# Four heads of a 16-row attention tile as 64 rows of one step

## The chip, the cores and the metric

The kernel runs on one core of one Trainium2 chip. The metric is device time in microseconds (us), from launch to the end of the program; less is better. TensorE is called PE below (PEld its weight loads), VectorE DVE, ScalarE ACT, GpSimd POOL, SyncE SP.

## The reference, cut to what matters

One layer of a hybrid decoder. After an RMSNorm and one input projection, a pool branch and an attention branch are computed, gated, and projected out. The attention branch is the one that the change touches. A prompt of 16 + 1024 = 1040 rows attends to itself; for every row an indexer has chosen up to 256 keys; eight query heads share two key heads (four query heads each), and head h is penalised by a slope times the distance:

```
s = q . k * HEAD_DIM ** -0.5
s = s - slope[h] * (t - key)          # slope[h] = 2 ** -(h + 1), h = 0..7
p = softmax(where(chosen, s, -inf))   # over the 1040 keys
o = p @ v                             # then * silu(z_attn)
```

Eight decode samples are attended to afterwards, with paged caches, in code of their own.

## The kernel before, in words

Every engine runs a list of instructions in the order written, and waits on counters (semaphores). The stages in order of time: input norm and projection, indexer and top-k beside it, more projection with the pool branch, prompt attention (about 1209 to 1408 us from the span's start), sample attention, output projection.

**Units and steps.** The 1040 prompt rows are 9 tiles of 128 rows; the last, tile 8, has 16 rows (`TAIL`). Attention goes through the tiles from 8 down to 0 (`ATILES`), and each tile through its two key heads g: the 18 units of `AUNITS` (L539), so that units 0 and 1 are the 16-row tile and units 2 and 3 the 128-row tile 7. A unit has four steps, one for each query head r, so there are `NHEAD` = 72 steps (L540). Step k is worked on by all engines in turn:

- PE, `scores(k)` (L1699): the scores of one head, query rows x keys, as three products in split precision (`qh`x`akh`, `qh`x`akl`, `ql`x`akh`), each in pieces of up to 512 keys, into one of two PSUM regions (`score_bank`). It waits until DVE has read step k-2 (`abias`), for the last 16 keys of the 1040 until DVE has read step k-1, and at the first step of a tile for that tile's `ql` (`aq_lo`).
- DVE, loop at L1373: adds the distances (`dist_of(i)`) to the scores, writes the sum to `prob` and takes its maximum (L1383, counter `abias`), multiplies the maximum by minus the slope (L1386, `amax`), then `normalize` of step k-2: the reciprocal of its row sum (L1351), and for even r also the product (L1357). After that come, where due, `query_rest` (L1330: `ql` of the next tile, at r = 2 of a tile's second unit) and `gate` (L1359: output times gate of the unit three back, at r = 0; it waits for all that unit's value products, `pv_mm`).
- ACT, loop at L1012, in this order: copies of turned blocks (L1021), where due `query_parts` (L997: `qh` of the next tile), the exponential of step k-1 (L1033, it waits for `amax`), and for odd r the product with the reciprocal of step k-2 (L1041, it waits for `inverse`).

`prob` has `NPROB` = 3 buffers (L54), one for each of three successive units. At the first step of a unit u >= 3, DVE waits until PE has turned all blocks of unit u-3 (`p_turned`).

**The back half.** A step's probabilities are used `LAG` = 7 steps later (`back_blocks`, L543): at k = 7 and on, a quarter of the unit's key blocks in each step (`quarter`). For each block of 128 keys PE turns the four heads' probabilities (four transposes, L1752) into one of two PSUM banks, ACT copies them to `pts` (L1021), and PE multiplies values with them (`weighted`, L1722 and L1732). PE issues the product of a block after the transposes of the next one; the product of a step's last block comes after the scores of the next step. For the 16-row tile the four heads' transposes of a block give 4 x 16 = 64 columns.

**Around it.** Distances are made by DVE before attention (L1320 to L1324), from `spos`, which nothing reads afterwards. SP loads the queries of a tile (`load_q`, L693), the gates (`load_z`, L702), and stores outputs as they are gated. Its loads of `qin` for the first two tiles wait for the last projection, and the first `load_z` for the last two projection blocks to be stored.

Of the kernel before, what the change touches and what calls it, by code (L numbers as in the profile page):

```python
# [13 lines left out]
F32 = mybir.dt.float32  # L14
# [62 lines left out]
def banks(width):  # L77
# [4 lines left out]

K_ID, K_TQ, K_ESEL, K_ONEB, K_SLOPE, K_CINV, K_STATE, K_S = np.cumsum(
    [0, 128, NTILE, 64, 8, 1, 4 * 16, 4 * 8]).tolist()
K_ALL = K_S + L


def constants():
    c = np.zeros((128, K_ALL), np.float32)
    p = np.arange(128)  # L90
    c[:, K_ID:K_ID + 128] = np.eye(128)
    c[:, K_S:K_S + L] = np.arange(L)[None]
    for i in range(NTILE):
        c[:, K_TQ + i] = -(128 * i + p)
    c[32:40, K_TQ + NTILE - 1] = -PAST
    for b in range(NSAMP):
        c[32 + b, K_ESEL + 8 * b:K_ESEL + 8 * b + 8] = 1
        c[16 * b:16 * b + 16, K_ONEB + b] = 1
    c[:, K_SLOPE] = 2.0 ** -(p % 8 + 1)
    for g in range(4):  # L100
        w = 2 << g
        c[:, K_CINV + 16 * g:K_CINV + 16 * g + 16] = 1 / np.minimum(np.arange(16) + 1, w)
        for b in range(NSAMP):
            c[15 * b + 16 - w:15 * b + 15, K_STATE + 8 * g + b] = 1
    return c


def build(nc, io):
# [19 lines left out]
    with ExitStack() as top:  # L128
# [82 lines left out]
        with ExitStack() as c1:  # L211
# [40 lines left out]
        for name in ("cst_in", "g_in", "x_in0", "x_in1", "x_in2", "x_sq", "x_rms", "x_sqrt", "x_scaled", "x_scaled_rest",  # L252
# [333 lines left out]
        def _(sp):  # L586
# [231 lines left out]
        def _(act):  # L818
# [178 lines left out]
            def query_parts(s):  # L997

                act.wait_ge(S[f"aq_in{s % 2}"], 16 * (s // 2 + 1))
                if s >= 2:  # L1000
                    act.wait_ge(S["aqk"], 8 * (s - 1))
                c = cols_of(ATILES[s])
                nc.scalar.activation(qh[:, s % 2, :, 0:c], qin[:, s % 2, :, 0:c], ACT.Copy).then_inc(S["aq_hi"], 1)

# [7 lines left out]
            for k in range(NHEAD + LAG):  # L1012

                for v, j in back_blocks(k):
# [8 lines left out]
                    t += 1  # L1023
                if k < NHEAD and k % (4 * KVH) == 4 * KVH - 3 and k // (4 * KVH) + 1 < NTILE:
                    query_parts(k // (4 * KVH) + 1)

                if 1 <= k <= NHEAD:
                    u, r = divmod(k - 1, 4)
                    n, w = rows_of(AUNITS[u][0]), keys_of(AUNITS[u][0])
                    act.wait_ge(S["amax"], k)  # L1030
                    x = prob[0:n, u % NPROB, r, 0:w]
                    h = 4 * AUNITS[u][1] + r
                    nc.scalar.activation(x, x, ACT.Exp, bias=ast[0:n, 0, u % NPROB, r:r + 1], scale=slope(h),  # L1033
                                         accum_out=ast[0:n, 1, u % NPROB, r:r + 1]).then_inc(S["aexp"], 1)

                if k % 2 and 3 <= k < NHEAD + 2:
                    u, r = divmod(k - 2, 4)
                    n, w = rows_of(AUNITS[u][0]), keys_of(AUNITS[u][0])
                    act.wait_ge(S["inverse"], (k - 1) // 2)
                    x = prob[0:n, u % NPROB, r, 0:w]  # L1040
                    nc.scalar.activation(x, x, ACT.Copy, scale=ast[0:n, 2, u % NPROB, r:r + 1]).then_inc(S["normed1"], 1)  # L1041
# [111 lines left out]
        def _(dve):  # L1153
# [163 lines left out]
            for t in TOPK_TILES:  # L1317
                n = 128 if t < NTILE - 1 else 40
                x = score_of(t)[0:n, :]
                chain(nc.vector.tensor_scalar(x, x, (NEG_TAKEN + NEG_MASK) / 2, NEG_BIAS, ALU.is_gt, ALU.mult))  # L1320
                chain(nc.vector.scalar_tensor_tensor(out=x, in0=x, scalar=cst[0:n, K_TQ + t:K_TQ + t + 1],
                                                     in1=spos[0:n, 0:keys_of(t)], op0=ALU.add, op1=ALU.add))
            for t in range(FIRST_TOPK):
# [6 lines left out]
            def query_rest(s):  # L1330

                dve.wait_ge(S["aq_hi"], s + 1)
                c = cols_of(ATILES[s])
                nc.vector.tensor_tensor(ql[:, s % 2, :, 0:c], qin[:, s % 2, :, 0:c],
                                        qh[:, s % 2, :, 0:c].bitcast(F32), ALU.subtract).then_inc(S["aq_lo"], 1)

# [10 lines left out]
            def normalize(u, r):  # L1347
                i, g = AUNITS[u]
                n, w = rows_of(i), keys_of(i)
                dve.wait_ge(S["aexp"], 4 * u + r + 1)  # L1350
                inverse = nc.vector.reciprocal(ast[0:n, 2, u % NPROB, r:r + 1], ast[0:n, 1, u % NPROB, r:r + 1])  # L1351
# [20 lines left out]

            for k in range(NHEAD):  # L1373
                u, r = divmod(k, 4)
                i, g = AUNITS[u]
                n, w = rows_of(i), keys_of(i)
                dve.wait_ge(S["aqk"], k + 1)
                if u >= NPROB and r == 0:
# [3 lines left out]
                peak = ast[0:n, 0, u % NPROB, r:r + 1]  # L1382
                nc.vector.tensor_tensor_reduce(x, dist_of(i)[0:n, :], psf[0:n, o:o + w], 1.0, NEG_TAKEN, ALU.add,  # L1383
                                               ALU.max, peak).then_inc(S["abias"], 1)
                dve.wait_ge(S["abias"], k + 1)
                nc.vector.tensor_scalar(peak, peak, -slope(4 * g + r), None, ALU.mult).then_inc(S["amax"], 1)  # L1386
                if k >= 2:
                    normalize(*divmod(k - 2, 4))
                if g == KVH - 1 and r == 2 and u // KVH + 1 < NTILE:
                    query_rest(u // KVH + 1)  # L1390
# [130 lines left out]
        def _(pe):  # L1521
# [177 lines left out]
            def scores(k):  # L1699

                u, r = divmod(k, 4)
                i, g = AUNITS[u]
                n, w = rows_of(i), keys_of(i)
                if g == 0 and r == 0:
# [8 lines left out]
                for part in ([x for x in pieces if x not in rest], rest):  # L1713
                    if part is rest and rest and k:
                        pe.wait_ge(S["abias"], k)
                    for q, m in ((qh, akh), (qh, akl), (ql, akh)):
                        for c, cw in part:
                            last = nc.tensor.matmul(psf[0:n, o + c:o + c + cw], q[:, qbuf(u), 4 * g + r, 0:n],  # L1718
                                                    m[:, g, c:c + cw], start=m is akh and q is qh, stop=q is ql)
                last.then_inc(S["aqk"], 1)  # L1720

            def weighted(t, v, j):  # L1722
# [7 lines left out]
                if j == 0 and v == 1:  # L1730
                    pe.wait_ge(S["abias"], 4 * KVH)
                nc.tensor.matmul(ps[:, out_bank(v), 0:4 * n], kvtok[0:kn, j, 256 + 128 * g:256 + 128 * g + 128],  # L1732
# [3 lines left out]
            for k in range(NHEAD + LAG):  # L1736
# [5 lines left out]
                for v, j in back_blocks(k):  # L1742
# [237 lines left out]
```

## Time and profile before

| | |
|---|---|
| median of 3 runs | 1909.57 us (1908.47 to 1912.28) |
| profiled execution | 1913.45 us, its span 1911.8 us |
| mean granted PE clock | 0.981 of 2.4 GHz |
| busy, PE / PEld / DVE / ACT / POOL | 95% / 86% / 51% / 31% / 12% |
| DMA | 200.04 MB, mean 105 GB/s |

The profile is of one execution. Times in it are microseconds from the span's start. Idle time of an engine is put down to what released it; a busy PE is not PE at its peak.

### The profile page before, as it was taken

How to read it: one execution, taken by the hardware profiler on the slowest of the kernel's cores; microseconds unless marked ns; L12 is line 12 of the kernel's file. 1: busy time of each engine (PE TensorE's matmuls, PEld its weight loads, DVE VectorE, ACT ScalarE, POOL GpSimd, SP SyncE). 2: the span in 40 equal slices, each digit the busy share in tenths (PEclk: the TensorE clock that was granted, in tenths of full speed). 3: DMA queues.
4: the chain of work that ended last, by engine and by line, in shares of the span. 5: the costliest groups of instructions: out<-in, count | busy, mean ns of one | idle time of the engine just before them, and what ended most of it. 6: DMA issues, size and time to landing. Idle time of an engine off the chain costs nothing.

```text
span 1911.8 us, 26779 instructions
## 1 busy us (share of the span) xinstructions
PE 1810.8 (95%) x10630; PEld 1645.3 (86%) x10630; DVE 977.9 (51%) x1579; ACT 594.1 (31%) x880; POOL 236.3 (12%) x236
## 2 busy tenths in 40 slices
PE   5999999998999999999999999899988899999996
PEld 4899889977999999999999999566554599999996
DVE  7511277767876665656565656654532321212365
ACT  6311255551111211111111111666643312212343
POOL 5200000012000003031332510200022000000020
PEclk8999999999999989999999999999999999999998
DMA  7132332213322223232324231523357452122485
GB/s 237 48 106 91 83 88 68 58 54 83 98 80 67 66 69 116 68 128 72 124 67 140 68 112 45 158 64 100 94 169 230 157 155 67 56 67 66 134 243 191
DMA packets 252273, 200.04 MB, mean 105 GB/s; under 512 B 24912, under 2 KB 233416, under 8 KB 249479
## 3 DMA queue, kind: packets, MB, share of 16 engines
q1 hardware_dynamic: 236273, 146.07, 26.9%
q10 hardware_dynamic: 10590, 38.79, 5.4%
q0 software_dynamic: 5312, 13.83, 2.2%
q8 instruction: 67, 1.10, 0.2%
q14 instruction: 31, 0.25, 0.0%
HBM read 156.20 MB, written 42.90 MB: 104 GB/s over the span
## 4 chain that ended last, share of the span: by engine, by line
PE 84%; DVE 6%; ACT 4%; DMA 2%; issue 2%; SPq 2%; POOL 0%; ACTq 0%; DVEq 0%; POOLq 0%
PE ps L365 48%; PE ps L1859 18%; PE ps L1595 4%; PE ps L1732 4%; PE ps L1718 2%; PE ps L1792 2%; PE ps L1821 2%; ACT pts L1021 1%; PE ps L1752 1%; PE ps L1667 1%; PE ps L1842 1%; PE ps L1781 1%; DVE wlo L335 1%; DMA orow<-mix_scratch 1%; DVE alo L1169 1%
## 5 line engine op out<-in xcount | busy, mean ns | idle before, releaser
L335 DVE TENSOR_TENSOR wlo<-wraw,whi 128x1024 fp32r<-128x1024 f32 x152 | 195.5, 1287 | 633.8 <-ACT whi L326 633.5
L365 PE MATMUL ps<-ahi,whi 128*128 128x344 f32 (+3 forms) x1984 | 443.8, 327 | 5.9 <-ACT stage L526 3.2
L365 PE MATMUL ps<-ahi,wlo 128*128 128x344 f32 (+3 forms) x1984 | 439.1, 325 | 0.0
L365 PE MATMUL ps<-alo,whi 128*128 128x344 f32 (+3 forms) x1984 | 437.9, 324 | 0.0
L365 PEld LDWEIGHTS ps<-ahi,whi 128*128 128x128 f32 x1984 | 339.8, 190 | 11.4 <-ACT stage L526 4.5
L365 PEld LDWEIGHTS ps<-alo,whi 128*128 128x128 f32 x1984 | 340.4, 189 | 0.0
L365 PEld LDWEIGHTS ps<-ahi,wlo 128*128 128x128 f32 x1984 | 339.4, 189 | 0.0
L1859 PE MATMUL ps<-oparts,whi 128*128 128x376 f32 (+1 forms) x1536 | 322.9, 324 | 6.5 <-DVE oparts L1410 6.5
L326 ACT ACTIVATE whi<-wraw 128x1024 fp32r<-128x1024 f32 x152 | 160.8, 1059 | 471.3 <-PE ps L365 313.8
L1859 PEld LDWEIGHTS ps<-oparts,whi 128*128 128x128 f32 x1536 | 261.3, 190 | 8.7 <-DVE oparts L1410 8.3
L1859 PE MATMUL ps<-oparts,wlo 128*128 128x376 f32 (+1 forms) x768 | 205.0, 321 | 0.0
L1272 DVE MATCH_REPLACE8 score<-m,score 128x384 f32<-128x384 f32 (+6 forms) x224 | 204.3, 925 | 0.0
L1262 DVE MAX8 m<-score 128x8 f32<-128x384 f32 (+6 forms) x224 | 192.0, 927 | 0.4 <-DVE score L1272 0.2
L1859 PEld LDWEIGHTS ps<-oparts,wlo 128*128 128x128 f32 x768 | 141.6, 190 | 0.0
L1732 PE MATMUL ps<-pts,kvtok 128*128 128x512 f32 (+1 forms) x180 | 85.9, 559 | 15.2 <-ACT pts L1021 14.9
L521 ACT ACTIVATE stage<-ps 128x1032 f32<-128x1032 f32 x24 | 24.8, 1033 | 214.6 <-PE ps L365 214.5
L1383 DVE CUSTOM_DVE_ANT_0 prob<-score,ps 16x1040 f32<-16x1040 f32 (+6 forms) x56 | 52.4, 935 | 70.5 <-PE ps L1718 70.3
L1244 DVE SCALAR_TENSOR_TENSOR score<-wraw,wsc,score 128x384 f32<-128x384 f32 (+6 forms) x56 | 57.2, 1022 | 23.5 <-ACT wraw L889 21.5
L1595 PE MATMUL ps<-khi,qst 128*128 128x512 f32 (+3 forms) x208 | 60.6, 355 | 7.4 <-ACT wraw L889 4.8
L1244 DVE SCALAR_TENSOR_TENSOR score<-relub,wsc,score 128x384 f32<-128x384 f32 (+6 forms) x56 | 56.0, 1000 | 22.0 <-ACT relub L889 18.9
L1954 POOL TENSOR_TENSOR late<-late 128x512 f32<-128x512 f32 (+1 forms) x9 | 14.3, 1618 | 405.6 <-ACT ps L1101 405.6
L1021 ACT ACTIVATE pts<-ps 128x512 f32<-128x512 f32 (+2 forms) x90 | 44.3, 519 | 56.2 <-PE ps L1752 55.6
(199 smaller groups left out, 1680.3 us busy)
## 6 DMA issues: line engine op xcount, KB each, us to landing
wraw<-w_in SPq DMA_DIRECT2D x88, 512.0 KB, 3.8
wraw<-w_out SPq DMA_DIRECT2D x64, 512.0 KB, 4.2
proj_scratch<-stage ACTq DMA_DIRECT2D x36, 524.0 KB, 2.7
orow<-mix_scratch SPq DMA_DIRECT2D x16, 524.0 KB, 7.1
xt<-x_prompt SPq DMA_DIRECT2D x7, 1024.0 KB, 5.7
qraw<-proj_scratch SPq DMA_DIRECT2D x24, 256.0 KB, 4.4
fh<-x_prompt SPq DMA_DIRECT2D x5, 1024.0 KB, 9.2
y_prompt<-fh ACTq DMA_DIRECT2D x5, 1024.0 KB, 4.8
```

Of the source, the lines that this page charges most:

```text
L326: nc.scalar.activation(hi[:, s, :, 0:width], wraw[:, 2 * p + s, :, 0:width], ACT.Copy).then_inc(S["w_hi"], 1)
L335: nc.vector.tensor_tensor(lo[:, s, :, 0:width], wraw[:, 2 * p + s, :, 0:width], hi[:, s, :, 0:width].bitcast(F32), ALU.subtract).then_inc( ...
L365: last = nc.tensor.matmul(ps[0:width, 3 * pair(n) + c, 0:tn], w[:, s, k, 0:width], m[:, a, t0:t0 + tn], start=(a == 0 and w is hi and m is ...
L1021: nc.scalar.activation(pts[0:kn, t % 2, 0:w], ps[0:kn, 5 + t % 2, 0:w], ACT.Copy).then_inc(S["pt_copied"], 1)
L1244: nc.vector.scalar_tensor_tensor(out=out, in0=relu_of(u)[0:rows, 0:keys_of(i)], scalar=wsc[0:rows, i, 8 * h + k:8 * h + k + 1], in1=out, o ...
L1262: x = nc.vector.max(m8[0:r, m, :], score_of(t)[0:r, :])
L1272: x = nc.vector.match_replace(score_of(t)[0:r, :], m8[0:r, m, :], score_of(t)[0:r, :], NEG_TAKEN)
L1383: nc.vector.tensor_tensor_reduce(x, dist_of(i)[0:n, :], psf[0:n, o:o + w], 1.0, NEG_TAKEN, ALU.add, ALU.max, peak).then_inc(S["abias"], 1)
L1595: last = nc.tensor.matmul(psf[0:rows, o + c:o + c + cw], qst[:, n % 2, k, 0:rows], m[:, c:c + cw], start=m is khi, stop=m is klo)
L1718: last = nc.tensor.matmul(psf[0:n, o + c:o + c + cw], q[:, qbuf(u), 4 * g + r, 0:n], m[:, g, c:c + cw], start=m is akh and q is qh, stop=q ...
L1732: nc.tensor.matmul(ps[:, out_bank(v), 0:4 * n], kvtok[0:kn, j, 256 + 128 * g:256 + 128 * g + 128], pts[0:kn, t % 2, 0:4 * n], start=j == 0 ...
L1859: last = nc.tensor.matmul(ps[:, 3 * pair(n) + c, 0:tn], w[:, s, k, :], oparts[:, a, x, t0:t0 + tn], start=a == 0 and w is whi and x == 0, ...
```

## The change

Steps of the two units of tile 8 become one each (`packed`): the four heads of a key head, 16 rows each, lie side by side as 64 stationary columns, so one `scores` call gives 64 rows x 1040 keys. There are 66 steps instead of 72. What was a number of the head becomes a column of constants with one value a row: the slope as the scale of the exponential, minus the slope as the factor of the maximum. The distances of the tile's 16 rows are needed on 64 rows: SP copies them four times, SBUF to SBUF, into `dist4`, which lies where `spos` was; DVE waits for the copies at step 0. The queries of tile 8 are split into a packed layout, prompt rows alone. All 9 blocks of a packed unit are turned in one step, with one transpose of 64 rows a block. `query_parts` and `query_rest` of tile 7, which were due at r = 1 and r = 2 of unit 1, are due at its only step. `LAG`, `NPROB` and the place of `gate` stay.

```diff
@@ constants() @@
+    for g in range(KVH):
+        c[:, K_PACKED + g] = 2.0 ** -(4 * g + p // TAIL + 1)
+        c[:, K_PACKED + KVH + g] = -c[:, K_PACKED + g]
...
+            with ExitStack() as c2:
+                dist4 = sb("dist4", [4 * TAIL, L], F32, c2)
             spos = sb("spos", [128, L], F32, c1)
...
-        NHEAD = 4 * len(AUNITS)
+        def packed(u):
+            return AUNITS[u][0] == NTILE - 1
+        def heads_of(u):
+            return 1 if packed(u) else 4
+        def lanes_of(u):
+            return 4 * TAIL if packed(u) else 128
+        STEPS = [(u, r) for u in range(len(AUNITS)) for r in range(heads_of(u))]
+        STEP_AT = {x: k for k, x in enumerate(STEPS)}
+        NHEAD = len(STEPS)
+        def query_tiles(s, tile):
+            if ATILES[s] == NTILE - 1:
+                return tile[:, 0, 0, :].rearrange("p (h t) -> p h t", t=TAIL)
+            return tile[:, s % 2, :, 0:rows_of(ATILES[s])]
+        def steps_to(u):
+            return sum(heads_of(v) for v in range(u))
+        def halves_to(u, odd):
+            return sum(r % 2 == odd for v in range(u) for r in range(heads_of(v)))
...
@@ back_blocks(k) @@
-            v, r = divmod(k - LAG, 4)
-            return [(v, j) for j in quarter(AUNITS[v][0], r)]
+            v, r = STEPS[k - LAG]
+            return [(v, j) for j in (range(AUNITS[v][0] + 1) if packed(v) else quarter(AUNITS[v][0], r))]
...
@@ SP @@
             load_q(1)
+            sp.wait_ge(S["dist_made"], FIRST_TOPK)
+            sp.wait_ge(S["last_biased"], 1)
+            for h in range(4):
+                sp.dma_start(dist4[TAIL * h:TAIL * h + TAIL, :], score_of(NTILE - 1)[0:TAIL, :]
+                             ).then_inc(S["dist_spread"], 16)
...
@@ ACT @@
-                if k < NHEAD and k % (4 * KVH) == 4 * KVH - 3 and k // (4 * KVH) + 1 < NTILE:
-                    query_parts(k // (4 * KVH) + 1)
+                if k < NHEAD:
+                    u, r = STEPS[k]
+                    if AUNITS[u][1] == KVH - 1 and r == (0 if packed(u) else 1) and u // KVH + 1 < NTILE:
+                        query_parts(u // KVH + 1)
...
+                    steep = cst[0:n, K_PACKED + g:K_PACKED + g + 1] if packed(u) else slope(4 * g + r)
+                    nc.scalar.activation(x, x, ACT.Exp, bias=ast[0:n, 0, u % NPROB, r:r + 1], scale=steep,
...
@@ DVE @@
+                if k == 0:
+                    dve.wait_ge(S["dist_spread"], 16 * 4)
                 dve.wait_ge(S["aqk"], k + 1)
                 if u >= NPROB and r == 0:
                     dve.wait_ge(S["p_turned"], blocks_to(u - NPROB + 1))
...
+                far = dist4[:, :] if packed(u) else dist_of(i)[0:n, :]
+                nc.vector.tensor_tensor_reduce(x, far, psf[0:n, o:o + w], 1.0, NEG_TAKEN, ALU.add,
                                                ALU.max, peak).then_inc(S["abias"], 1)
...
-                if g == KVH - 1 and r == 2 and u // KVH + 1 < NTILE:
+                if g == KVH - 1 and r == (0 if packed(u) else 2) and u // KVH + 1 < NTILE:
                     query_rest(u // KVH + 1)
                 if r == 0 and u >= 3:
                     gate(u - 3)
...
@@ PE: scores, and the back half @@
+                        rows = q[:, 0, 0, n * g:n * g + n] if packed(u) else q[:, qbuf(u), 4 * g + r, 0:n]
...
-                    for h in range(4):
+                    n = lanes_of(v)
+                    for h in range(heads_of(v)):
                         last = nc.tensor.transpose(ps[0:kn, 5 + t % 2, n * h:n * h + n],
                                                    prob[0:n, v % NPROB, h, 128 * j:128 * j + kn], ident[0:n, 0:n])
```

## Rows read from the trace of the kernel before

**Rows 1.** The page: busy time by engine, and the chain that ended last
```profile
PE 1810.8 (95%) x10630; PEld 1645.3 (86%) x10630; DVE 977.9 (51%) x1579; ACT 594.1 (31%) x880; POOL 236.3 (12%) x236
PE 84%; DVE 6%; ACT 4%; DMA 2%; issue 2%; SPq 2%; POOL 0%; ACTq 0%; DVEq 0%; POOLq 0%
```
**Rows 2.** Windows: stretch, us; busy PE, PEld, DVE, ACT, POOL; PE clock; DMA share; GB/s
```profile
1208.75:1225.42 16.67, 14.72 (x82) 5.75 (x82) 13.26 (x31) 12.26 (x19) 6.01 (x11) 0.95 0.81 256
1225.42:1246.51 21.09, 19.63 (x138) 16.25 (x139) 14.80 (x39) 15.70 (x36) 7.50 (x14) 1.00 0.44 124
1246.51:1408.11 161.60, 148.35 (x682) 95.53 (x682) 85.83 (x283) 108.19 (x227) 0.00 (x0) 1.00 0.30 82
```
**Rows 3.** Timeline of PE: start us, us, engine line op, tiles, count [idle before]
```profile
1208.75 1.03 PE L1718 MATMUL ps<-akh,qh 128*16 128x512 f32 x2 [0.68 <-ACT kvtok L1010]
...
1225.42 0.73 PE L1718 MATMUL ps<-akh,qh 128*128 128x512 f32 x2
...
1226.92 0.33 PE L1732 MATMUL ps<-pts,kvtok 128*128 128x64 f32 x2
...
1232.79 0.66 PE L1752 MATMUL ps<-cst,prob 16*128 16x16 f32 x8
1233.52 0.43 PE L1732 MATMUL ps<-pts,kvtok 128*128 128x64 f32 x2
1233.89 0.26 PE L1752 MATMUL ps<-cst,prob 16*16 16x16 f32 x4
1234.07 0.43 PE L1732 MATMUL ps<-pts,kvtok 128*128 128x64 f32 x2
...
1246.51 0.70 PE L1718 MATMUL ps<-akh,qh 128*128 128x512 f32 x2
```
**Rows 4.** Timeline of DVE, steps of 16 and of 128 rows
```profile
1211.35 1.23 DVE L1383 CUSTOM_DVE_ANT_0 prob<-score,ps 16x1040 f32<-16x1040 f32 x1 [3.02 <-PE ps L1718]
...
1216.67 1.22 DVE L1383 CUSTOM_DVE_ANT_0 prob<-score,ps 16x1040 f32<-16x1040 f32 x1
...
1218.22 1.23 DVE L1383 CUSTOM_DVE_ANT_0 prob<-score,ps 16x1040 f32<-16x1040 f32 x1
...
1220.41 1.22 DVE L1383 CUSTOM_DVE_ANT_0 prob<-score,ps 16x1040 f32<-16x1040 f32 x1
...
1224.16 1.21 DVE L1334 TENSOR_TENSOR ql<-qin,qh 128x1024 fp32r<-128x1024 f32 x1
...
1227.12 1.22 DVE L1383 CUSTOM_DVE_ANT_0 prob<-score,ps 128x1024 f32<-128x1024 f32 x1 [0.35 <-PE ps L1718]
...
1241.06 0.21 DVE L1369 TENSOR_TENSOR osb<-ps,zin 128x64 f32<-128x64 f32 x1
```
**Rows 5.** Timeline of ACT, same stretch
```profile
1218.17 1.16 ACT L1041 ACTIVATE prob<-prob,ast 16x1040 f32<-16x1040 f32 x1 [1.00 <-DVE ast L1351]
1219.24 1.16 ACT L1033 ACTIVATE prob<-prob,ast 16x1040 f32<-16x1040 f32 x1
...
1220.39 1.04 ACT L1003 ACTIVATE qh<-qin 128x1024 fp32r<-128x1024 f32 x1
...
1234.18 0.21 ACT L1021 ACTIVATE pts<-ps 16x64 f32<-16x64 f32 x1 [0.46 <-PE ps L1752]
```
**Rows 6.** Windows around the start of attention, columns as in rows 2
```profile
1202.00:1206.50 4.50, 0.91 (x7) 0.44 (x5) 3.35 (x5) 3.39 (x7) 0.00 (x0) 1.00 0.74 227
1207.00:1207.50 0.50, 0.50 (x6) 0.36 (x5) 0.50 (x2) 0.00 (x0) 0.00 (x0) 0.66 0.00 0
1210.50:1211.00 0.50, 0.50 (x5) 0.21 (x4) 0.00 (x0) 0.00 (x0) 0.44 (x2) 0.93 1.11 389
```
**Rows 7.** Timeline of SP's queue: start us, us of issuing, what, count
```profile
1199.64 0.99 SPq L699 DMA_DIRECT2D qin<-proj_scratch  x2
1206.48 1.00 SPq L706 DMA_DIRECT2D zin<-proj_scratch  x2
```
**Rows 8.** DMA issues from 1195 to 1245: count, KB each, median us to landing
```profile
wslot<-cache_k POOLq DMA_DIRECT2D x16, 128.0 KB, 2.5
qin<-proj_scratch SPq DMA_DIRECT2D x3, 512.0 KB, 6.4
```

More of the change, by code:

```diff
@@ L79, in banks @@
     return [(c, min(BANK, width - c)) for c in range(0, width, BANK)]
[L83 to L84 removed]
+K_ID, K_TQ, K_ESEL, K_ONEB, K_SLOPE, K_PACKED, K_CINV, K_STATE, K_S = np.cumsum(
+    [0, 128, NTILE, 64, 8, 1, 4, 4 * 16, 4 * 8]).tolist()
 K_ALL = K_S + L
@@ L1000, in query_parts @@
                 if s >= 2:
-                    act.wait_ge(S["aqk"], 8 * (s - 1))
-                c = cols_of(ATILES[s])
-                nc.scalar.activation(qh[:, s % 2, :, 0:c], qin[:, s % 2, :, 0:c], ACT.Copy).then_inc(S["aq_hi"], 1)
+                    act.wait_ge(S["aqk"], steps_to(KVH * (s - 1)))
+                c = rows_of(ATILES[s])
+                nc.scalar.activation(query_tiles(s, qh), qin[:, s % 2, :, 0:c], ACT.Copy).then_inc(S["aq_hi"], 1)
             query_parts(0)
@@ L1023, in _ @@
                     t += 1
-                if k < NHEAD and k % (4 * KVH) == 4 * KVH - 3 and k // (4 * KVH) + 1 < NTILE:
-                    query_parts(k // (4 * KVH) + 1)
+                if k < NHEAD:
+                    u, r = STEPS[k]
+                    if AUNITS[u][1] == KVH - 1 and r == (0 if packed(u) else 1) and u // KVH + 1 < NTILE:
+                        query_parts(u // KVH + 1)
                 if 1 <= k <= NHEAD:
-                    u, r = divmod(k - 1, 4)
-                    n, w = rows_of(AUNITS[u][0]), keys_of(AUNITS[u][0])
+                    u, r = STEPS[k - 1]
+                    n, w = lanes_of(u), keys_of(AUNITS[u][0])
                     act.wait_ge(S["amax"], k)
                     x = prob[0:n, u % NPROB, r, 0:w]
-                    h = 4 * AUNITS[u][1] + r
-                    nc.scalar.activation(x, x, ACT.Exp, bias=ast[0:n, 0, u % NPROB, r:r + 1], scale=slope(h),
+                    g = AUNITS[u][1]
+                    steep = cst[0:n, K_PACKED + g:K_PACKED + g + 1] if packed(u) else slope(4 * g + r)
+                    nc.scalar.activation(x, x, ACT.Exp, bias=ast[0:n, 0, u % NPROB, r:r + 1], scale=steep,
                                          accum_out=ast[0:n, 1, u % NPROB, r:r + 1]).then_inc(S["aexp"], 1)
[L1036 to L1039, printed above, removed]
+                if 2 <= k < NHEAD + 2 and STEPS[k - 2][1] % 2:
+                    u, r = STEPS[k - 2]
+                    n, w = lanes_of(u), keys_of(AUNITS[u][0])
+                    act.wait_ge(S["inverse"], halves_to(u, 1) + r // 2 + 1)
                     x = prob[0:n, u % NPROB, r, 0:w]
@@ L1320, in _ @@
                 chain(nc.vector.tensor_scalar(x, x, (NEG_TAKEN + NEG_MASK) / 2, NEG_BIAS, ALU.is_gt, ALU.mult))
-                chain(nc.vector.scalar_tensor_tensor(out=x, in0=x, scalar=cst[0:n, K_TQ + t:K_TQ + t + 1],
-                                                     in1=spos[0:n, 0:keys_of(t)], op0=ALU.add, op1=ALU.add))
+                biased = nc.vector.scalar_tensor_tensor(out=x, in0=x, scalar=cst[0:n, K_TQ + t:K_TQ + t + 1],
+                                                        in1=spos[0:n, 0:keys_of(t)], op0=ALU.add, op1=ALU.add)
+                if t == NTILE - 1:
+                    biased.then_inc(S["last_biased"], 1)
+                    dve.wait_ge(S["last_biased"], 1)
+                else:
+                    chain(biased)
             for t in range(FIRST_TOPK):
@@ L1332, in query_rest @@
                 dve.wait_ge(S["aq_hi"], s + 1)
-                c = cols_of(ATILES[s])
-                nc.vector.tensor_tensor(ql[:, s % 2, :, 0:c], qin[:, s % 2, :, 0:c],
-                                        qh[:, s % 2, :, 0:c].bitcast(F32), ALU.subtract).then_inc(S["aq_lo"], 1)
+                c = rows_of(ATILES[s])
+                nc.vector.tensor_tensor(query_tiles(s, ql), qin[:, s % 2, :, 0:c],
+                                        query_tiles(s, qh).bitcast(F32), ALU.subtract).then_inc(S["aq_lo"], 1)
             dve.wait_ge(S["aq_in0"], 16)
@@ L1699, in scores @@
             def scores(k):
-                u, r = divmod(k, 4)
+                u, r = STEPS[k]
                 i, g = AUNITS[u]
-                n, w = rows_of(i), keys_of(i)
+                n, w = lanes_of(u), keys_of(i)
                 if g == 0 and r == 0:
@@ L1716, in scores @@
                     for q, m in ((qh, akh), (qh, akl), (ql, akh)):
+                        rows = q[:, 0, 0, n * g:n * g + n] if packed(u) else q[:, qbuf(u), 4 * g + r, 0:n]
                         for c, cw in part:
-                            last = nc.tensor.matmul(psf[0:n, o + c:o + c + cw], q[:, qbuf(u), 4 * g + r, 0:n],
+                            last = nc.tensor.matmul(psf[0:n, o + c:o + c + cw], rows,
                                                     m[:, g, c:c + cw], start=m is akh and q is qh, stop=q is ql)
```

23 lines of the change are left out of this document (12 added, 11 removed).

## The prediction

> **What bounds the kernel now.** I read the page's first and fourth part first: the reader is to see that PE is busy 95% of the span and holds 84% of the chain that ended last [rows 1]. So only what shortens PE's own list, or a wait in it, can move the end, and the change touches one stage. I then cut that stage with windows: the first eight steps (16 rows each, 16.67 us), the next seven, which score tile 7 while 16 of the 18 blocks of the 16-row tile come back (21.09 us), and the rest, 161.60 us, whose steps the change leaves as they are [rows 2]. In the first window ACT and DVE are busy three quarters of the time too: DVE's readings of the scores follow each other without idle, 1.55 us apart where `normalize` gives only a reciprocal and 2.19 us where it also multiplies, a mean of 1.87, while PE needs 1.50 us to issue a step's scores [rows 3, 4]. So there DVE's order sets the pace, not PE. From 1246.51 on PE has no such slack (busy 148.35 of 161.60 us). That point, PE's first score matmul of the 16th step, is the 10th step after the change, (unit 3, r = 3) in both. Before, it comes 1246.51 - 1208.75 = 37.76 us after the first score matmul [rows 3]. The prediction is this interval of the changed kernel, since what follows is the same list.
>
> **What goes, on its face.** Six steps at 1.87 us of DVE's time (11.2 us), and three of four transposes in each of 18 blocks: two blocks' transposes are issued in 0.73 us, so about 0.06 to 0.09 each by rows 3, 54 of them some 3.2 us at 0.06. Together 14.4 us. A reading of 16x1040 takes 1.23 us and one of 128x1024 1.22 us [rows 4], so 64 rows cost a step nothing. Scale and factor from a column instead of a number: the product at L1041 has its scale from a column and takes the 1.16 us of the exponential [rows 5], so I take zero, from -0.1 to +0.1 for two steps.
>
> **What the old orders do with the new steps.** LAG, NPROB and the place of `gate` are counted in steps or units, and two units of one step each break their spacing. I follow the lists, with t = 0 at the first score matmul (1208.75) and durations from rows 3 to 5.
> 1. Reading 0 starts at 2.60 as before (1211.35), reading 1 at 4.15. Then DVE makes `ql` of tile 7, formerly in step 6, now in step 1: 5.5 to 6.7 (1.21). PE's step 2 needs it and starts at 6.75. Before, step 2 was another 16-row step and waited for nothing of the kind: here PE idles about 2.7 us.
> 2. Reading 2 starts 1.70 after its scores (1227.12 - 1225.42), at 8.45. Steps 2, 3 and 4 normalize (0,0), (1,0) and (2,0), all the long kind: 3 x 2.19, so reading 5 is at 15.0, read out at 16.3. Scores of step 7 wait for that: 16.3 to 17.8.
> 3. Reading 6 is the first of unit 3 and reuses unit 0's `prob`: DVE waits until all nine blocks of unit 0 are turned. Formerly they were, over steps 7 to 10, before step 12. Now they are turned in step 7, so DVE stands still from 16.5. ACT first multiplies (2,1) at 16.55 (1.07 until the next) and takes the exponential of step 5 (1.15), so the first block is copied at 18.8 (0.21) and its product starts at 19.05.
> 4. A block then costs PE 0.37 from product to next transposes (1233.52 to 1233.89), and for one transpose instead of four 0.10 of the 0.18 to the following product (1233.89 to 1234.07): 0.47. No row shows such a burst. Below, the 0.37 alone; above, 0.66, from rows 2: (21.09 - 7 x 1.50) / 16 blocks with all waits. I take 0.47. The ninth transpose starts 6 x 0.47 + 0.37 = 3.2 after the first product and is out at 22.5.
> 5. Reading 6: 22.5 to 23.75. PE's step 8 waits for it: 23.8 to 25.3, then the ninth product (0.43) until 25.75. DVE stands in `gate(0)` for that product: 0.21, and reading 7 starts at 26.0. Its reciprocal of (2,3) comes at 27.5. ACT, whose copies for unit 1's burst stand behind that product, multiplies until 28.6 (1.07), and the first product of unit 1 starts at 28.85. PE idles nearly 3 us.
> 6. Eight products, 7 x 0.47 = 3.3, and 0.26 to the next scores: step 9 starts at 32.4.
>
> So 32.4 against 37.8, 5.4 us less: of 14.4 the waits keep 9.
>
> **The clock.** Between 1202 and 1206.5 PE was busy for 0.91 of 4.50 us; then the clock fell to 1.2 GHz (0.66 mean in the half us from 1207, so at 1207.2) and was back at 2.4 GHz after 1.8 us of scores (0.93 from 1210.5, so at 1210.6) [rows 6]. After the change there are two stretches without scores, 17.8 to 23.8 and 25.3 to 32.4, with transposes, 64-column products and idle. No row shows whether the clock falls there. Below: 0. Above: one low stretch of 3.4 us for each, all of it work at half speed, 1.7 us each, 3.4 together. I take half, 1.7, since part of such a stretch falls on waits.
>
> **The copies.** SP issues two loads at 1199.64 (0.99 us) and then nothing until 1206.48 [rows 7]. The four copies, at 0.5 us each, are issued by about 1202.7. Such a copy is 66 KB; from the nearest rows it lands in 2.5 us (128 KB) to 6.4 us (512 KB) [rows 8], by 1205.2 to 1209.1. DVE needs it at 1211.35, so it costs nothing; the cover is DVE's own wait for the first scores. Each us beyond that would cost one us. Queued behind the copies are `load_z`, whose first reader is `gate(0)` near 1234, and the stores of k and v. The distances are made long before, and the load of tile 7's queries, now read by ACT at 1208.7 instead of at 1220.39 [rows 5], is issued ahead of the copies, lands by 1207, and has 1.7 us to spare. The Trainium skill (SBUF — State Buffer, section "Door 1: The DMA port swizzle") says that partitions 0 to 15, from which all four copies read, reach only 4 of 16 ports, 104 GB/s measured there; an estimate by that page is 266 KB / 104 GB/s = 2.6 us for all four beside the fixed part, against 1.2 us at the 227 GB/s of rows 6. By the one as by the other they land before 1211.35, by the page's rate with 1.4 us less to spare; no row here shows such a copy.
>
> **Sum.** -5.4 + 1.7 = -3.7 us. The profiled execution took 1913.45 us, 3.9 above the median shown; what I subtract is the same few us in either, so 1909.57 - 3.7 = 1905.9. Its own range: block cost 0.37 gives -1.2 and 0.66 gives +2.3 over 12 intervals, the clock -1.7 to +1.7: not all ends at once, 1903 to 1909.
>
> **Rivals.**
> (a) The waits don't bind and the 14.4 us come out: 1895.2. For it: DVE's pace. Against: three waits in the lists, each on work issued a step later. 0.05.
> (b) Blocks at 0.66 and two low stretches eat the gain: -5.4 + 2.3 + 3.4 = +0.3, 1909.9. For it: in the 15 steps before PE idles 3.4 us in all [rows 2], here more than that in two gaps alone. Against: an interval with one transpose should not cost what one with four does. 0.10.
> (c) Slower: the copies land late. DVE's step 0 holds the whole stage, at 1 us each us; with the -3.7 it decides from 1215.05, and at 1220, 17 us after the last issue, the time is 1914.5. For it: loads, store and copies share the queues in a stretch with a DMA share of 0.74 [rows 6]. Against: 2 to 6 us to spare by rows 8. 0.05.
> (d) What is gained at the start is given back behind it, so that the stage ends when it did: no change, 1909.6. Against: PE's list is full from 1246.51 on and everything after waits for it. 0.02.
>
> **How the numbers follow.** Forecast 0.78, (a) to (d) as given. About 0.2%, 3.8 us, is what can be told from no change; the forecast's centre lies just inside, so its 0.78 splits 0.38 faster, 0.40 same. Faster 0.38 + 0.05 = 0.43; same 0.40 + 0.10 + 0.02 = 0.52; slower 0.05. The range takes in (b), (d) and the fast end: 1902 to 1910.3.
>
> **What would show it.** Right: between step 1's and step 2's scores PE idle about 2.7 us until `ql`; reading 6 released by L1752; PE's step 8 released by L1383; a second gap near 3 us until a copy at L1021; 18 blocks in two bursts; 10th step's scores 32 to 36 us after the first. Low clock after either burst bears out the clock's term. Wrong: an interval near 23 us (rival a), or DVE idle before reading 0 on a DMA (rival c).

## The result and the profile after

The changed kernel takes 1915.37 us (median of 7 runs, 1912.93 to 1917.40) against 1909.57: a ratio of 1.0026, 95% interval [1.0015, 1.0037]. It is 5.8 us slower, where 3.7 us less was forecast, and the time lies outside the forecast range of 1902 to 1910.3. The profiled execution took 1915.37 us, its span is 1913.7, its mean granted PE clock 0.976 (before 0.981).

The page answers [rows 1]: PE still holds 84% of the chain that ended last.

```profile
PE 1806.9 (94%) x10522; PEld 1642.6 (86%) x10522; DVE 967.7 (51%) x1553; ACT 583.6 (30%) x864; POOL 235.7 (12%) x236
PE 84%; DVE 6%; ACT 4%; DMA 2%; issue 2%; SPq 2%; POOL 0%; ACTq 0%; DVEq 0%; POOLq 0%
```

PE has 108 matmuls less and is busy only 3.9 us less. The place is the attention stage. These windows (columns as in [rows 2]) run from the first step's scores to the 10th's, from there to the 13th's, and to near the end of prompt attention:

```profile
1208.41:1249.21 40.80, 32.83 (x112) 23.08 (x113) 19.02 (x43) 17.88 (x38) 13.18 (x24) 0.71 0.57 169
1249.21:1263.22 14.01, 13.26 (x56) 8.87 (x56) 4.98 (x14) 7.67 (x14) 0.00 (x0) 0.88 0.18 41
1263.22:1411.00 147.78, 136.00 (x626) 87.29 (x624) 78.54 (x267) 99.64 (x212) 0.00 (x0) 1.00 0.31 86
```

The 10th step's scores come 40.80 us after the first (before 37.76, forecast 32.4 + 1.7), and the clock, 1.00 in the third window, is 0.71 and 0.88 in the first two. The same stretch of the kernel before, from its first step to its 19th, which is the 13th after the change, in one window:

```profile
1208.75:1258.99 50.24, 46.09 (x275) 29.91 (x275) 34.08 (x83) 35.85 (x67) 13.50 (x24) 0.98 0.50 148
```

And of the changed kernel:

```profile
1208.41:1263.22 54.81, 46.09 (x166) 31.95 (x167) 24.00 (x57) 25.55 (x51) 13.18 (x24) 0.75 0.47 136
```

These two rows are the result in short. PE does 109 matmuls less (108 on the page; a record can be missing) and is busy for exactly as long, 46.09 us, because it runs at a mean clock of 0.75; and it is idle for 54.81 - 46.09 = 8.72 us instead of 4.15. That the busy times are equal is chance: the low clock took just what the missing matmuls saved. So the 4.57 us between the two stretches come out as the idle time that the change added, though the low clock is what keeps the stretch from being shorter than before: the same 166 matmuls take 35.50 us in the last experiment.

The two gaps stand in PE's timeline where the prediction put them, and so do the stretches at half speed (compare the score products, 1.06 here and 0.62 to 0.63 at 2.4 GHz, and the distance from one 64-column product to the next):

```profile
1213.09 0.20 PE L1771 MATMUL ps<-akh,ql 128*64 128x16 f32 x1
1215.99 1.22 PE L1771 MATMUL ps<-akh,qh 128*128 128x512 f32 x2 [2.70 <-DVE ql L1382]
1217.01 1.06 PE L1771 MATMUL ps<-akl,qh 128*128 128x512 f32 x2
...
1228.75 0.33 PE L1807 MATMUL ps<-cst,prob 64*128 64x64 f32 x2
1229.84 0.43 PE L1785 MATMUL ps<-pts,kvtok 128*128 128x64 f32 x2 [0.76 <-ACT pts L1061]
1230.21 0.27 PE L1807 MATMUL ps<-cst,prob 64*128 64x64 f32 x1
1230.41 0.43 PE L1785 MATMUL ps<-pts,kvtok 128*128 128x64 f32 x2
...
1236.17 1.22 PE L1771 MATMUL ps<-akh,qh 128*128 128x512 f32 x2 [0.81 <-DVE ast L1434]
...
1242.46 0.69 PE L1785 MATMUL ps<-pts,kvtok 128*128 128x64 f32 x2 [2.73 <-ACT pts L1061]
1243.08 0.37 PE L1807 MATMUL ps<-cst,prob 64*128 64x64 f32 x1
1243.38 0.69 PE L1785 MATMUL ps<-pts,kvtok 128*128 128x64 f32 x2
```

A block costs 0.57 us at 2.4 GHz (1229.84 to 1230.41) and 0.92 at 1.2 GHz (1242.46 to 1243.38). The windows that follow the clock through the stage:

```profile
1208.41:1212.00 3.59, 3.59 (x11) 2.11 (x12) 0.34 (x1) 2.18 (x2) 2.10 (x4) 0.53 1.10 361
1212.00:1213.30 1.30, 1.29 (x8) 0.65 (x6) 1.10 (x3) 0.13 (x1) 0.10 (x1) 1.00 1.24 248
1213.30:1216.00 2.70, 0.01 (x1) 0.01 (x1) 2.58 (x4) 2.37 (x3) 1.61 (x3) 0.85 0.90 275
1216.00:1221.00 5.00, 5.00 (x12) 3.98 (x13) 1.97 (x5) 0.78 (x3) 0.00 (x1) 0.50 1.01 327
...
1222.00:1232.00 10.00, 8.29 (x37) 5.71 (x36) 5.19 (x14) 5.65 (x12) 4.74 (x9) 1.00 0.34 97
1232.00:1239.00 7.00, 6.18 (x18) 4.21 (x18) 2.31 (x6) 3.07 (x7) 2.70 (x5) 0.52 0.42 126
1239.00:1242.40 3.40, 0.72 (x5) 0.49 (x4) 2.83 (x9) 1.25 (x3) 1.61 (x3) 0.99 0.42 72
1242.40:1252.70 10.30, 10.24 (x32) 7.44 (x32) 2.53 (x5) 2.80 (x11) 0.00 (x0) 0.50 0.22 69
```

The clock falls in the gap before step 2, again in the first burst of blocks, and again at the end of the gap before the second burst; it stays at 1.2 GHz through that burst and the scores behind it, although PE is busy for 10.24 of those 10.30 us. In the first of these stretches PE does nothing but full-size scores, busy for 5.00 of 5.00 us, and the clock is 0.50 all the same. Since the clock shows 0.50 at 1.2 GHz, 2 x (1 - 0.75) x 54.81, or 27 us of the 55, ran at 1.2 GHz, against some 2 of 50 before, all of them at the stage's start. That start is longer too: 3.4 us of scores at 1.2 GHz (0.53 over the first 3.59 us) instead of 1.85, and reading 0 comes 3.25 us after the first scores instead of 2.60.

The waits on DVE (answering [rows 4]), where reading 6 and `gate(0)` stand:

```profile
1211.66 1.23 DVE L1434 CUSTOM_DVE_ANT_0 prob<-dist,ps 64x1040 f32<-64x1040 f32 x1 [4.04 <-PE ps L1771]
...
1214.73 1.21 DVE L1382 TENSOR_TENSOR ql<-qin,qh 128x1024 fp32r<-128x1024 f32 x1
...
1218.96 1.22 DVE L1434 CUSTOM_DVE_ANT_0 prob<-score,ps 128x1024 f32<-128x1024 f32 x1 [3.02 <-PE ps L1771]
...
1234.89 1.22 DVE L1434 CUSTOM_DVE_ANT_0 prob<-score,ps 128x1024 f32<-128x1024 f32 x1 [7.52 <-PE ps L1807]
...
1239.50 0.23 DVE L1417 TENSOR_TENSOR osb<-ps,zin 128x64 f32<-128x64 f32 x1 [2.23 <-PE ps L1785]
```

And the copies in SP's queue (answering [rows 7]), then their row among the DMA issues (answering [rows 8]; count, KB each, median us to landing):

```profile
1199.98 3.41 SPq L749 DMA_DIRECT2D dist<-score  x4
```
```profile
dist<-score SPq DMA_DIRECT2D x4, 65.0 KB, 4.9
```

### The profile page after: what moved, and what is told of

Its sections match the earlier page's. It is cut to its first block, busy times and chain, and to the rows that moved or that the text cites. A ratio compares the mean times of both kernels' runs of the same rounds, so it can differ in the third digit from the quotient of the medians.

```text
span 1913.7 us, 26525 instructions
## 1 busy us (share of the span) xinstructions
PE 1806.9 (94%) x10522; PEld 1642.6 (86%) x10522; DVE 967.7 (51%) x1553; ACT 583.6 (30%) x864; POOL 235.7 (12%) x236
## 4 chain that ended last, share of the span: by engine, by line
PE 84%; DVE 6%; ACT 4%; DMA 2%; issue 2%; SPq 2%; POOL 0%; ACTq 0%; DVEq 0%; POOLq 0%
PE ps L370 48%; PE ps L1914 18%; PE ps L1785 4%; PE ps L1647 4%; PE ps L1771 2%; PE ps L1847 2%; PE ps L1876 2%; PE ps L1807 1%; ACT pts L1061 1%; PE ps L1719 1%; PE ps L1897 1%; PE ps L1836 1%; DVE wlo L340 1%; DVE alo L1212 1%; DMA orow<-mix_scratch 1%
## 5 line engine op out<-in xcount | busy, mean ns | idle before, releaser
L1434 DVE CUSTOM_DVE_ANT_0 prob<-score,ps 128x1024 f32<-128x1024 f32 (+5 forms) x48 | 42.5, 886 | 79.5 <-PE ps L1771 71.8
```

The lines of the kernel that those rows point to most:

```text
L1434: nc.vector.tensor_tensor_reduce(x, far, psf[0:n, o:o + w], 1.0, NEG_TAKEN, ALU.add, ALU.max, peak).then_inc(S["abias"], 1)
```

## Experiments

Theory of the clock: the gaps and the bursts let PE's clock fall, and work at half speed costs more than the gaps themselves. Theory of the waits: only the idle time of the gaps counts. Theory of the rows: the 64-row work, or the copies, are dear in themselves; it falls with the spread below, which has both and is faster than the kernel before. The runs of the kernel before beside these had medians of 1911.0 to 1911.1 us. "10th" and "13th" are the starts of those steps' scores, in us from the first step's; the last two columns are from one window over the stretch to the 13th step of the profiled execution: PE's idle time (idle products count as busy), and the time at 1.2 GHz reckoned as above ("low").

| kernel | time, us | ratio to before | 10th | 13th | PE idle | low |
|---|---|---|---|---|---|---|
| before | 1909.57 | 1 | 37.76 | 50.24 | 4.15 | 2 |
| after | 1915.37 | 1.0026 [1.0015, 1.0037] | 40.80 | 54.81 | 8.72 | 27 |
| early ql | 1910.73 | 0.9995 [0.9986, 1.0005] | 35.79 | 50.27 | 6.26 | 24 |
| before, early ql | 1910.66 | 0.9999 [0.9990, 1.0008] | 36.66 | 49.14 | 3.42 | 2 |
| one buffer | 1915.72 | 1.0027 [1.0016, 1.0039] | 39.27 | 55.48 | 8.13 | 31 |
| early ql, one buffer | 1907.58 | 0.9986 [0.9977, 0.9995] | 34.36 | 48.37 | 5.81 | 17 |
| idle products | 1911.63 | 0.9999 [0.9984, 1.0015] | 42.05 | 55.47 | 2.70 | 17 |
| spread | 1904.53 | 0.9969 [0.9958, 0.9980] | 31.26 | 45.26 | 6.89 | 11 |
| spread, idle products | 1906.56 | 0.9976 [0.9968, 0.9985] | 32.60 | 45.09 | 4.41 | 10 |
| spread, early ql | 1903.43 | 0.9961 [0.9949, 0.9974] | 29.96 | 42.44 | 4.13 | 11 |
| taper, early ql | 1901.38 | 0.9949 [0.9935, 0.9962] | 27.21 | 39.73 | 2.95 | 7 |
| late taper, early ql | 1897.28 | 0.9930 [0.9917, 0.9944] | 26.07 | 38.56 | 3.06 | 3 |

**Early ql.** `qh` and `ql` of tile 7 are made before the first step, so the gap before step 2 goes.

```diff
@@ ACT, ahead of its steps @@
+            query_parts(1)
...
@@ DVE, ahead of its steps @@
+            query_rest(1)
...
@@ DVE, in its steps; ACT's place of query_parts alike @@
-                if g == KVH - 1 and r == (0 if packed(u) else 2) and u // KVH + 1 < NTILE:
+                if g == KVH - 1 and r == 2 and u // KVH + 1 < NTILE:
```

> The split of tile 7's queries (query_parts(1) on ACT, query_rest(1) on DVE) stands before the step loop, in DVE's idle time before the first scores; nothing else changes. Clock theory (the gaps in PE's list let its clock fall, and the low clock costs more than the gaps): the 2.7 us gap before step 2 goes and with it the 6 us of low clock that follow it; the 10th step's scores come 36 to 38 us after the first instead of 40.8, total 1910.5 to 1912.5. Waits theory (the gaps themselves are the cost, low clock falls mostly on waits): 2.7 us less, at most, 38 us and 1912.7. Rows theory (64-row work is itself dearer, or the copies): no change beyond 1 us, 1915.

Measured: the 10th step at 35.79, a little sooner than either theory had it, and 1910.73 us, as the clock's theory had it. A gap of 2.70 us gone moves the 10th step by 5.0: the score steps 2 and 3 ran at full clock as well. The bursts stay; from 1228 the clock is low for all of 20 us:

```profile
1210.00:1228.00 18.00, 15.66 (x71) 10.64 (x69) 10.67 (x25) 10.23 (x21) 6.44 (x12) 0.97 0.74 221
1228.00:1248.00 20.00, 16.58 (x53) 12.02 (x53) 8.58 (x21) 6.69 (x18) 5.39 (x10) 0.50 0.34 97
```

The theory of the waits (2.7 us) falls for this gap. As a control, the same edit in the kernel before:

> The kernel before, unpacked, with the same early split of tile 7's queries: a control for what that move gives without packed rows. There the split stood in steps 5 and 6 among eight short steps and PE waited little. Both theories: 1 to 1.5 us (one DVE operation of 1.21 us out of a DVE-bound stretch), ratio 0.9990 to 1.0000. If it gives 4 us or more, the gain of the early split has nothing to do with the gap that packing made.

Measured: 1910.66 us, no difference; the 13th step comes 1.1 us sooner, which is less than the times can tell (the interval is 0.9990 to 1.0008). So the edit is worth little by itself; it mends a gap that the packing made.

**One buffer.** Units 0 and 1 share one `prob` buffer, so reading 6 waits for no block; the bursts stay.

```diff
+        def pslot(u):
+
+            return 0 if packed(u) else (u - 1) % NPROB
+
+        def pcol(u, r):
+
+            return u if packed(u) else r
...
@@ DVE; pslot(u) and pcol(u, r) replace u % NPROB and r wherever prob and ast are used @@
-                if u >= NPROB and r == 0:
+                if u > NPROB and r == 0:
```

> Units 0 and 1 share one buffer of prob (columns of head 0 and of head 1), so reading 6 finds a free buffer and no longer waits for unit 0's nine transposes; bursts, gate(0) and the early gap stay. Forecast's list: DVE reads step 6 right after step 5, so PE's step 8 follows the first burst without the gap of 1.3 us; gate(0) still waits for the ninth product and holds reading 7, its reciprocal, ACT's product and the second burst's first copy. So 1.3 us and little more by the waits theory: 1913 to 1914.5. By the clock theory the second gap is still there and the low clock with it, but step 8's scores come at a higher clock: 1911 to 1914.

Measured: the wait is gone and the 10th step is 1.5 us sooner, but the 13th is 0.7 later, and the time is the same, 1915.72, above the ranges of both theories. Step 10 stood in a longer low stretch: its first two products take 1.74 us, those of step 11, once the clock is back, 0.98:

```profile
1253.16 1.74 PE L1779 MATMUL ps<-akh,qh 128*128 128x512 f32 x2
...
1258.69 0.98 PE L1779 MATMUL ps<-akh,qh 128*128 128x512 f32 x2
```

With early ql as well:

> The changed kernel with ql of tile 7 made ahead of the steps, and units 0 and 1 in one prob buffer, so that reading 6 waits for no block; the two bursts of nine blocks stay. Theory of the waits: against the early ql alone (10th step at 35.8, 12 steps after the changed kernel's first 50.27) the 0.81 us ahead of step 8 goes and nothing comes back: 10th step 34.7 to 35.1, the 13th step 49.2 to 49.6. Theory of the clock: the bursts stay as thin as they were, the clock falls in the first or right behind it, and of the wait less than half is kept: the 13th step at 49.8 to 50.8, time 0.9985 to 1.0 of before.

Measured: 34.36 and 48.37, 1907.58 us. The time is in the range of the clock's theory; the 13th step is 1.9 us sooner than with the early ql alone, more than either theory expected, though in a profiled execution of 1905.53 us, 2 us below the median. The same edit that gave back everything in one kernel kept more than its wait in the other. In both the sign goes with the low clock: 27 to 31 us there, 24 to 17 here.

**Idle products.** Products whose result nothing reads fill the gaps and stand between the blocks. All waits stay, and PE gets one more, for `gate(0)`, ahead of the filling before the second burst.

```diff
+                if k == 2:
+                    fill(14, 7)
+                if k == 8:
+                    fill(5, 2)
...
+                    if packed(v) and j == 1:
+                        if v == 1:
+                            pe.wait_ge(S["gated"], 1)
+                        fill(3 if v == 0 else 13, out_bank(1 - v))
...
+                    if packed(v) and j >= 2:
+                        fill(1, out_bank(1 - v))
```

> All waits stay as in the changed kernel; PE gets idle work in its gaps: products of akh with itself, 384 columns each, into PSUM columns that nothing reads: 14 before step 2, 5 before step 8, 3 and 13 in the gaps at the head of the two bursts, one after each block's product. Clock theory: the clock stays at 2.4 GHz from step 2 on, the 10th step's scores come at 34 to 37 us instead of 40.8, total 1908 to 1912. Waits theory: the gaps are as long as before, the fillers cost up to 2 us of PE more: 1915 to 1917.

Measured: 1911.63 us, in the range of the clock's theory, but with the widest spread of all (1906.10 to 1918.91), so inconclusive as a time. The profiled execution is the one of 1918.91. In it steps 2 and 3 ran at full clock, and the clock still fell late in the first burst, from a block each 0.80 us to one each 1.25:

```profile
1231.35 0.44 PE L1785 MATMUL ps<-pts,kvtok 128*128 128x64 f32 x2
...
1232.15 0.43 PE L1785 MATMUL ps<-pts,kvtok 128*128 128x64 f32 x2
...
1234.88 0.69 PE L1785 MATMUL ps<-pts,kvtok 128*128 128x64 f32 x2
...
1236.13 0.69 PE L1785 MATMUL ps<-pts,kvtok 128*128 128x64 f32 x2
```

**Spread.** The 18 blocks in six steps, three a step, instead of nine in each of two.

```diff
+            if 3 <= k < 9:
+                return [((k - 3) // 3, j) for j in range(3 * (k % 3), 3 * (k % 3) + 3)]
```

> The 18 blocks of the packed units come back three a step in steps 3 to 8 (unit 0 in 3 to 5, unit 1 in 6 to 8) instead of nine in step 7 and nine in step 8; the early gap before step 2 stays. Both waits of the second half go: unit 0 is turned before reading 6 needs its buffer, and gate(0) finds its products done. Clock theory: one step's scores (1.5 us) and three blocks (3 x 0.57) make 3.2 us a step without a gap, the clock stays at 2.4 GHz from about step 4: 10th step's scores at 29 to 31 us instead of 40.8, and no low clock behind them: total 1902 to 1905. Waits theory: the two gaps of 1.3 and 2.7 us and DVE's stall go, 4 to 6 us: 1909.5 to 1911.5. Rows theory: 1913 to 1915.

Measured: 31.26 and 1904.53 us, the expectation of the clock's theory for the time and 0.3 us past it for the step. No other single edit gave as much. Its row of the stretch to the 13th step has the changed kernel's 166 matmuls, busy for 7.7 us less and idle for 1.8 us less:

```profile
1207.02:1252.28 45.26, 38.37 (x166) 27.21 (x167) 24.20 (x57) 24.58 (x51) 13.60 (x24) 0.88 0.57 165
```

What stays is the early gap and two short low stretches, the second of them behind an idle 1.31 us in step 8. The expectation had neither that wait nor a low clock behind it:

```profile
1237.51 0.43 PE L1787 MATMUL ps<-pts,kvtok 128*128 128x64 f32 x2 [1.31 <-ACT pts L1063]
```
```profile
1238.00:1242.00 4.00, 4.00 (x14) 2.83 (x13) 2.01 (x3) 1.34 (x3) 1.61 (x3) 0.57 0.29 90
```

**Spread with idle products in the early gap.** Fourteen of them, and the gap's wait stays.

> Blocks spread three a step as in e2_spread; the 2.7 us wait before step 2 stays, but PE fills it with 14 products of akh with itself, 384 columns each, that nothing reads. The gap is as long, only the clock can change: in e2_spread step 2 ran at 1.2 GHz (2.72 us to the next step's scores). Clock theory: step 2 at 2.4 GHz, 1.5 us to the next; 1.2 to 2.5 us under e2_spread, ratio 0.9956 to 0.9963. Waits theory: the same as e2_spread or slower by what the fillers take, 0.9969 to 0.9972.

Measured: 1906.56 us, a miss: the clock's theory had 0.9956 to 0.9963, and the ratio is 0.9976, just above the range of the waits' theory. Step 2 ran at full clock, but the low stretch came some steps later, and the 13th step is where it was (45.09 against 45.26), in a profiled execution of 1903.68 us. First the row of the fillers, and step 2's first products:

```profile
1209.80 2.68 PE L1794 MATMUL ps<-akh 128*128 128x384 f32 x14
...
1212.65 0.73 PE L1773 MATMUL ps<-akh,qh 128*128 128x512 f32 x2 [0.17 <-DVE ql L1384]
```

Then the windows around the new low stretch:

```profile
1207.00:1218.00 11.00, 9.61 (x48) 6.95 (x46) 7.57 (x16) 3.38 (x8) 3.23 (x6) 0.93 1.01 309
1218.00:1225.40 7.40, 7.19 (x23) 5.60 (x24) 2.96 (x6) 2.96 (x8) 4.42 (x7) 0.55 0.39 109
```

So filling one gap did not keep the clock up; it put off the fall.

**Spread with early ql.**

> Early split of tile 7's queries and blocks spread three a step, together. Clock theory: no gap over 1 us is left before step 8, the clock stays up from step 2; 10th step's scores at 27 to 29 us after the first (31.3 with the spread alone), total 3 to 5 us under the spread alone, a ratio to before of 0.9945 to 0.9955. Waits theory: the 2.7 us gap alone, partly DVE-bound after it: 1 to 2.7 us under, 0.9955 to 0.9964.

Measured: 1903.43 us, ratio 0.9961, where the theory of the waits had it: the low stretch has moved too, to 1218.6 to 1225.4.

**Taper with early ql.** 4, 4, 4, 3, 2 and 1 blocks in steps 3 to 8.

```diff
+            if 3 <= k < 9:
+                count = (4, 4, 4, 3, 2, 1)
+                first = sum(count[:k - 3])
+                return [divmod(x, NTILE) for x in range(first, first + count[k - 3])]
```

> As e3_both, but the 18 blocks come back 4, 4, 4, 3, 2, 1 in steps 3 to 8, so that in step 8, where ACT still has the split of tile 6's queries, an exponential and a product ahead of its copies, only one is left. With three blocks PE idled 1.31 us there and its clock fell just behind. Clock theory: no gap and no low clock at the 10th step: 1.5 to 3 us under e3_both, ratio 0.9930 to 0.9945. Waits theory: 0 to 1.3 us under.

Measured: 1901.38 us, 2 us under the spread with early ql, as the clock's theory had it (1.5 to 3), though the ratio of 0.9949 is just short of its range. One low stretch is left, from about 1218 to 1221.3, behind an idle 0.86 us that waits for the first probabilities.

```profile
1212.50:1217.00 4.50, 3.49 (x18) 2.29 (x16) 4.19 (x10) 2.87 (x6) 1.62 (x3) 1.00 1.00 312
1217.00:1221.00 4.00, 3.90 (x13) 3.15 (x14) 1.56 (x5) 1.74 (x6) 0.00 (x0) 0.63 0.86 267
```

**Late taper with early ql.** `count = (0, 5, 4, 4, 3, 2)`.

> As the taper, but no block in step 3 (0, 5, 4, 4, 3, 2 blocks in steps 3 to 8). With the taper PE stood idle 0.86 us after the scores of step 3, because the first block's probabilities are normalized only at 1216.45, and the clock was low from about 1218 to 1221.3. Without blocks there the scores of step 4 can follow at once (their region is read out at 1215.4). Theory that thin stretches cost by the low clock: both go, 10th step 24.3 to 25.8 us after the first (taper 27.21), time 0.9935 to 0.9947 of before. Rival, only waits count: 0.9 to 1.2 us come out and no more, 26.0 to 26.4. Second rival, the low stretch just moves to the next thin place, as it did when the gap ahead of step 2 was filled: 27 to 28, no gain over the taper.

Measured: 1897.28 us, ratio 0.9930 [0.9917, 0.9944], clearly better than both kernels. The step is at 26.07, in the range of the rival that counts only waits; the ratio is a little below the range of the clock's theory (0.9935 to 0.9947); the second rival, no gain over the taper, is out. So the forecast numbers don't choose between the first two, but the clock itself does. From 1212.5 on it is 1.00 throughout:

```profile
1212.50:1247.47 34.97, 31.91 (x156) 22.72 (x155) 22.64 (x56) 22.61 (x49) 11.19 (x21) 1.00 0.63 174
```

The whole stretch to the 13th step, with the changed kernel's 166 matmuls:

```profile
1208.91:1247.47 38.56, 35.50 (x166) 24.86 (x167) 24.22 (x57) 24.79 (x51) 13.29 (x24) 0.96 0.67 192
```

Against the changed kernel's row of the same stretch, 46.09 - 35.50 = 10.6 us of busy time and 8.72 - 3.06 = 5.7 us of idle time are gone. So of the 16.3 us between the two orders, two thirds are time in which the same products ran at the lower clock, and one third is the waits.

## Why the prediction was wrong

- **What bounds the kernel**: right that PE's list decides; too short in its end. The 4.57 us lost up to the 13th step are the difference of the whole within its interval (2.9 to 7.1 us), and they are still there at the end of prompt attention: sample attention's first transposes start 149.52 us after that step before and 149.58 after (first row before, second after). Behind them the profiled execution of the kernel before (1913.45 us against its median of 1909.57) takes 2.4 us longer, so the two profiled spans differ by less than the medians. But the 10th step's start was not the whole of it: 3.04 us were lost up to there and 1.53 behind it, in the low clock that ran on to 1252.7.

```profile
1408.51 1.04 PE L1781 MATMUL ps<-cst,wslot 128*128 128x128 f32 x8
```
```profile
1412.80 1.04 PE L1836 MATMUL ps<-cst,wslot 128*128 128x128 f32 x8
```

- **What goes on its face, 14.4 us**: mostly there to be had. The late taper has 11.7 us less than before to the 13th step (some 1 of it by the early ql alone). Readings of 64 rows took 1.23 us, as forecast.
- **Steps 1 to 5, the waits**: right in kind and length, though each comes later than in the list, as told under the clock. The gap before step 2 is 2.70 us (forecast 2.7), released by `ql`; reading 6 is released by the transposes and PE's step 8 by that reading; the second gap is 2.73 us (nearly 3), until a copy that stands behind ACT's product.
- **Step 4, a block at 0.47**: 0.57 at full clock, in the range; over its 12 intervals that is 1.2 us more. From product to next transposes it is 0.37, as taken; to the following product it is 0.20 (1230.21 to 1230.41) and not 0.10. The 0.18 from which the 0.10 was taken is that of the last block, which has only 16 keys (16*16). That block with one transpose takes 0.15 (rows below, from the late taper), so there three transposes are worth 0.03. Blocks of 128 keys can be compared where two are turned back to back: 0.66 us for eight transposes before [rows 3], 0.33 for two after (1228.75). What a burst of such blocks would cost with four transposes each no run shows.

```profile
1223.97 0.22 PE L1813 MATMUL ps<-cst,prob 64*16 64x64 f32 x1
1224.12 0.43 PE L1791 MATMUL ps<-pts,kvtok 128*128 128x64 f32 x2
```

- **The copies**: no cost, as forecast, but 0.85 us to issue each instead of 0.5, and 4.9 us to land, in the bounds of 2.5 to 6.4. Reading 0 waited for PE. Rival (c) falls. The Trainium skill (SBUF — State Buffer, "Door 1: The DMA port swizzle"), by which four copies from partitions 0 to 15 share 4 ports, agrees in direction: 65 KB here took twice the 2.5 us of 128 KB in [rows 8]. No run tells its share from the queue's.
- **The clock's term failed.** It was taken as 1.7 us, with 0 to 3.4 as its bounds, "one low stretch of 3.4 us for each". Up to the 10th step PE was busy 32.83 us where the late taper's same products took 23.76, so the term was about 9 us; with the idle time as it was (40.80 - 32.83 = 7.97) and the late taper's busy time the 10th step would have come at 31.7, close to the 32.4 forecast without the clock. Against the forecast's own list, reading 0 came 0.65 us late, reading 2 2.1, step 8's scores 4.0, unit 1's first product 5.2 and step 9's scores 8.4; less the 1.2 for the blocks, that makes 7.2 us. Three things were missed. There were three low stretches, besides the longer one at the start: the gap before step 2 was counted as a wait and not as a place where the clock falls. A stretch need not end after 3.4 us: that length came from one row [rows 6]. Behind the gap before step 2 the clock was low through more than 5 us of unbroken scores, and through the second burst and the scores behind it for 10.3 us. And the scores of step 8 between the bursts ran at half speed too, since the clock was already low when they began.
- **Rival (b)** named the two mechanisms that took the gain, but priced the clock by the same 3.4 us: a length read from one stretch of other work bounds nothing.

What stays open: what exactly makes the clock fall at a place. Gaps of 2.70 and 2.73 us were followed by it, but so was an idle 0.86 us with blocks behind it, and the idle products of two kernels did not hold it. Nor does the length of a gap decide: the idle 1.31 us in the spread's step 8 was followed by a fall, the same wait in the late taper was not:

```profile
1234.73 0.43 PE L1791 MATMUL ps<-pts,kvtok 128*128 128x64 f32 x2 [1.30 <-ACT pts L1066]
```

No experiment changed the clock alone; that the order of the blocks and the early gap decide is shown, and that the low clock takes two thirds of the 16.3 us between the changed kernel and the late taper rests on the busy times of equal products.

## What to carry to other kernels

When a change makes work smaller, look at what the shape of the list becomes: work that was spread between big products, and now stands in a burst of small ones behind waits, can run at half the clock, and the scores behind it too. Move the distances that are counted in steps (lags, buffer reuse, due points) with the size of the steps: here the same packed steps are 0.3% slower with the old spacing and 0.7% faster with the blocks spread and the next tile's operand made early. For the clock take a range that reaches to half speed in every stretch behind a gap or without large products, with the work behind it, not one event's length from the trace.

## What the runs showed of the hardware

- A PE that the profile shows as busy without a break can stay at 1.2 GHz: 10.24 of 10.30 us busy, with single transposes, 64-column products and one step's scores, at a clock of 0.50; and 5.00 of 5.00 us busy with scores alone, at 0.50 too.
- From the transposes of a 16-key block to the product behind it 0.18 us passed with four transposes of 16 rows [rows 3] and 0.15 with one of 64: three small matmuls fewer took 0.03 us off.
- The time goes with the granted clock from run to run of the changed kernel: over its seven runs the correlation is -0.91, 0.89 us for each 0.001 of the mean clock (0.973 to 0.974 at 1917.3 to 1917.4 us, 0.977 at 1912.9 to 1914.7). In the nine kernels made from it the correlation is -0.52 to -0.93 and the slope 0.34 to 1.46 us; in the kernel before with early ql, whose clock stays within 0.981 to 0.984, it is 0.04.
- Copies of 65 KB from SBUF to SBUF took 4.9 us to land, twice the 2.5 us of 128 KB loads from memory, and 0.85 us each to issue.
